# A hybrid decoder step: recurrent tiles convolved in one piece or in thirds

**Profile.** The page is one execution under the profiler, slowest core; times in us unless marked ns, Lnnn a source line. Parts: engine busy times, 40 slices in busy tenths (PEclk is TensorE's granted clock), DMA queues, the critical chain, the costliest instruction groups (busy, mean ns, idle before and its releaser), DMA issues.

```text
span 488.9 us, 7901 instructions; the slowest of 8 cores (478.4 to 488.9 us)
## 1 busy us (share of the span) xinstructions
PE 460.0 (94%) x3214; PEld 434.6 (89%) x3214; DVE 282.3 (58%) x517; ACT 210.0 (43%) x344; POOL 91.6 (19%) x53
## 2 busy tenths in 40 slices
PE   7799998889999999999999999998999999999882
PEld 6788778889999999999999999997999999999872
DVE  2244334143185285676659558547869659668384
ACT  3465522041121342221223222127786786875942
POOL 0153310001120111110110101040541421430200
PEclk9599999899999999999999999999999999999999
DMA  7998629995262432102202202302253232132301
GB/s 166 328 308 283 207 85 309 327 300 180 52 235 87 130 131 86 54 34 86 85 4 86 87 4 83 123 19 86 57 217 105 73 104 97 59 114 99 130 3 44
DMA packets 20203, 61.94 MB, mean 127 GB/s; under 512 B 3912, under 2 KB 5576, under 8 KB 19656
## 3 DMA queue, kind: packets, MB, share of 16 engines
q1 hardware_dynamic: 20168, 61.44, 38.9%
HBM read 57.68 MB, written 3.76 MB: 126 GB/s over the span
## 4 chain that ended last, share of the span: by engine, by line
PE 82%; DMA 5%; ACT 4%; DVE 3%; SPq 2%; POOL 1%; issue 1%; POOLq 0%; ACTq 0%; DVEq 0%
PE bank L531 19%; PE bank L533 18%; PE bank L532 18%; PE bank L548 13%; DMA wraw<-in_w_stream 5%; PE bank L786 3%; PE bank L711 2%; ACT r_tva L1017 2%; PE bank L776 1%; POOL wlo L511 1%; DVE r_tva L1441 1%; PE bank L803 1%; PE bank L827 1%; PE bank L678 1%; PE bank L628 1%
## 5 line engine op out<-in xcount | busy, mean ns | idle before, releaser
L531 PE MATMUL bank<-xs,whi 128*128 128x344 f32 (+1 forms) x432 | 140.3, 325 | 0.4 <-ACT r_tva L1017 0.3
L532 PE MATMUL bank<-xs,whi 128*128 128x344 f32 (+1 forms) x432 | 137.6, 319 | 0.0
L533 PE MATMUL bank<-xs,wlo 128*128 128x344 f32 (+1 forms) x432 | 137.4, 318 | 0.0
L511 POOL TENSOR_TENSOR wlo<-wraw,whi 128x1024 fp32r<-128x1024 f32 x26 | 63.6, 2445 | 253.7 <-ACT whi L845 253.7
L531 PEld LDWEIGHTS bank<-xs,whi 128*128 128x128 f32 x432 | 81.2, 188 | 1.7 <-issue 1.3
L533 PEld LDWEIGHTS bank<-xs,wlo 128*128 128x128 f32 x432 | 81.2, 188 | 0.0
L532 PEld LDWEIGHTS bank<-xs,whi 128*128 128x128 f32 x432 | 81.2, 188 | 0.0
L548 PE MATMUL bank<-x_own,wraw 128*128 128x132 f32 (+1 forms) x544 | 69.3, 283 | 4.4 <-DMA wraw<-in_w_stream 3.0
L548 PEld LDWEIGHTS bank<-x_own,wraw 128*128 128x128 f32 x544 | 65.7, 194 | 7.7 <-issue 4.0
L1092 DVE SCALAR_TENSOR_TENSOR cy<-xpad,c_par,cy 128x1031 f32<-128x1031 f32 x30 | 42.9, 1430 | 1.1
L864 ACT ACTIVATE xpad<-bank 128x344 f32<-128x344 f32 x36 | 16.4, 455 | 62.0 <-PE bank L533 61.9
(11 more groups left out here) (279 smaller groups left out, 770.7 us busy)
## 6 DMA issues: line engine op xcount, KB each, us to landing
wraw<-in_w_stream SPq DMA_DIRECT2D x91, 512.0 KB, 4.1
x_raw<-in_xT SPq DMA_DIRECT2D x8, 514.0 KB, 10.5
m_raw<-in_memT SPq DMA_DIRECT2D x4, 256.0 KB, 9.2
ck<-in_cache_k SPq DMA_DIRECT2D x1, 1024.0 KB, 6.6
cv<-in_cache_v SPq DMA_DIRECT2D x1, 1024.0 KB, 13.1
out_mem_kT<-kT SPq DMA_DIRECT2D x1, 1024.0 KB, 16.7
out_mem_v<-vm SPq DMA_DIRECT2D x1, 1024.0 KB, 10.2
w_rg<-in_w_rg SPq DMA_DIRECT2D x8, 128.0 KB, 3.1
```

The source lines that it names most:

```text
L511: nc.gpsimd.tensor_tensor(wlo[:, n % SLOTS, :], wraw[:, n % SLOTS, :], whi[:, hi_slot(n), :].bitcast(F32), ALU.subtract).then_inc(lo_pool, 1)
L531: mm(out, lh, rh, start=first, stop=False, skip_group_check=skip)
L532: mm(out, lh, rl, start=False, stop=False, skip_group_check=skip)
L533: return mm(out, ll, rh, start=False, stop=last, skip_group_check=skip)
```

**Starting point.**

| what | value |
| --- | --- |
| time, median of 3 runs | 491.55 us (490.96 to 515.5) |
| profiled execution's own time, its span on the slowest core | 490.87 us, 488.9 us |
| PE busy | 460.0 us (94%) |
| DVE, ACT, POOL busy | 282.3, 210.0, 91.6 us |
| chain that ended last, by engine | PE 82%, DMA 5%, ACT 4%, DVE 3% |
| PE busy and granted clock from 8 to 12 us | 1.86 of 4 us, 1.00 |
| the same from 12 to 30 us | 13.64 of 18 us, 0.72 |
| the same from 375 to 390 us (R tiles) | 14.86 of 15 us, 1.00 |
| ACT, DVE busy from 375 to 390 us | 12.43, 10.18 us |
| table loads of ACT from 330 us on | L1036 x8, L985 x6, L1017, L1025 and L995 once each, 1.28 us each |
| copy of a third to xpad (L864), tanh of a gate's third (L1017, two to a third) | 0.45, 0.545 us |
| chain from 5.04 to 14.79 us | DMA of the second weight unit, 9.75 us |

**Task.**

```python
proj = xf @ w_in
rg_u = causal_conv(rg_x, rg_buf, rg_conv_w, rg_conv_b)          # width 4
r = sigmoid(rg_u @ w_a + b_a); i = sigmoid(rg_u @ w_i + b_i)    # 8 blocks of 128 x 128
log_a = -8 * r * softplus(-lam); a = exp(log_a)
h = scan(a, sqrt(-expm1(2 * log_a)) * (i * rg_u))               # h[t] = a[t] h[t-1] + b[t]
rg_out = h * silu(rg_gate)
# beside it: ssd_out (Mamba-2, chunked scan, gated RMSNorm) and xa_out (cross-attention to 256 memory tokens)
mix = concat([rg_out, ssd_out, xa_out]) @ w_out
y = layer_norm(alpha * xf + mix)
```

**Change tried.** The R tiles from the third one on are convolved in thirds as they come (RCA, RCB, RCC), their high parts are made in thirds (GHA, GHB, GHC), and the gates GT and GU stand in the tile's own stretch, GV in the next. GT, GU and GV take their banks from the turns of the small products. VectorE's part of FB goes to FC. Beside it the x tiles are loaded, split and used for DT eight units later, in the V stage, and 13 small parameter transfers become two, as packed arrays.

```diff
-        s += [("DT", (t - 3) // 2)] if t % 2 and t > 1 else []
+        s += [("DT", t - NT - 1)] if t > NT else []
...
+    s += [("R", 2), ("RA", 2), ("OS", 0), ("GT", 1), ("FB", 0), ("FC", 0), ("RM", 2), ("GU", 1), ("GV", 1)]
     for i in range(2, NT):
-        first, middle, end, copy = thirds("R", i)
-        s += [first, ("GH", i - 1), middle, ("FB", i - 2), end, ("GS", i - 1), copy, ("FC", i - 2), ("RCV", i), ("GT", i - 1), ("G", i),
-              ("GU", i - 1)]
-        s += [("OS", i - 2)] if i == 2 else []
-        s += [("GV", i - 1)] + ([("GH", 7)] if i == 7 else []) + [("FA", i - 1), ("OR", i - 2)]
-    s += [("OS", 1), ("GT", 7), ("GU", 7), ("GV", 7), ("GS", 7), ("FB", 6), ("OS", 2), ("FA", 7), ("FC", 6), ("OS", 3), ("FB", 7),
-          ("OS", 4), ("OR", 6), ("FC", 7), ("OS", 5), ("OS", 6), ("OS", 7), ("OR", 7), ("LN", 0)]
+        s += [("R", i), ("RA", i), ("GV", i - 1), ("RM", i)] if i > 2 else []
+        s += [("RCA", i), ("GHA", i), ("FA", i - 1), ("G", i), ("RB", i), ("GS", i), ("GT", i), ("RL", i), ("RCB", i), ("GHB", i),
+              ("FB", i - 1), ("OR", i - 2), ("GU", i), ("RX", i), ("RCC", i), ("FC", i - 1), ("GHC", i)]
+    s += [("OS", 1), ("OS", 2), ("GV", 7), ("FA", 7), ("OS", 3), ("OS", 4), ("FB", 7), ("FC", 7), ("OS", 5), ("OR", 6), ("OS", 6),
+          ("OS", 7), ("OR", 7), ("LN", 0)]
...
-RING_TURNS = dict(P=1, PM=1, PL=1, R=1, RM=1, RL=1, GT=2, GU=2, GV=2)
+RING_TURNS = dict(P=1, PM=1, PL=1, R=1, RM=1, RL=1)
...
-                if n < 2 * NT and n % 2:
-                    load_x(n // 2)
...
+                if NT - 1 <= n < 2 * NT - 1:
+                    load_x(n - NT + 1)
...
+                elif kind in ("RCA", "RCB", "RCC"):
+
+                    part = "ABC".index(kind[2])
+                    c0, c1 = CONV_THIRDS[part]
+                    x, y, par_i = xpad[:, (i + NG + NT) % 2, :], cy[:, i % 2, :], r_par[:, i, :]
+                    dve.wait_ge(*emptied(("R", "RM", "RL")[part], i, 0))
...
+                    convolve(y, x, c0, c1, par_i, par_i[:, 4:5], (rg_conv, 1))
...
-                elif kind == "FB":
+                elif kind == "FC":
                     cols = slice(K1, PADW)
                     r_th, r_v, r_a = (r_tva[i % 2][:, j] for j in range(3))
                     dve.wait_ge(rg_root, i + 1)
```

More of the change, by code:

```diff
@@ L21 @@
 from contextlib import ExitStack
+from itertools import accumulate
 import concourse.bass as bass
@@ L54 @@
 G0 = K1 - 1
+CONV_THIRDS = ((K1, 346), (346, 690), (690, PADW))
 GATE_THIRDS = ((G0, 346), (346, 690), (690, PADW))
@@ L67 @@
 AHEAD = 5
+PAR = tuple(accumulate((0, NT * 8, XBC * 5, 3, 5, P, P, P)))
+LATE = tuple(accumulate((0, NT * K1, NT, XBC * K1, NT * 2, NT * 2, NC)))
 IN_SHAPES = dict(
     xT=(P, NT, T), memT=(P, NT, NM), w_stream=(None, P, UNIT), w_dt=(P, NT, 32),
[L71 to L75, removed]
+    w_rg=(P, NT, 2, P), par=(P, PAR[-1]), late=(P, LATE[-1]),
+    h0T=(P, D), cache_k=(P, NT, NM), cache_v=(P, 2, D), c_mask=(P, P), c_smask=(DS, DS),
 )
@@ L110, in make_schedule @@
                                ("BC", 0), ("EA", 1), ("EA", 2), ("CV", 2), ("OX", 6), ("OX", 7)]
-    for t in range(NT + 1):
-        first, middle, end, copy = thirds("P", 3 + t) if t < NT - 1 else thirds("R", t - NT + 1)
-        s += [first] + ([("ST", t - 1)] if t else []) + [middle] + ([("S", 2 + t)] if t < NT else [("GH", 0)])
+    for t in range(NT - 1):
+        first, middle, end, copy = thirds("P", 3 + t)
+        s += [first] + ([("ST", t - 1)] if t else []) + [middle, ("S", 2 + t)]
@@ L115, in make_schedule @@
         s += [("ZS", t - 1)] if t else []
-        s += [end] + ([("YO", t - 1)] if t else []) + ([("STS", t // 4 - 1)] if t and t % 4 == 0 else []) + ([("Z", t), ("XT", t)] if t < NT else []) + [copy]
+        s += [end] + ([("YO", t - 1)] if t else []) + ([("STS", 0)] if t == 4 else []) + [("Z", t), ("XT", t), copy]
         s += [("SQ", t - 1)] if t else []
-        s += [] if t < NT else [("RMS", 1), ("GT", 0), ("G", 1), ("GU", 0), ("GS", 0), ("GV", 0)]
-        s += [("BC", t + 1)] if t < 3 else [("RMS", 0)] if t == 4 else [("G", 0)] if t == 7 else []
@@ L120, in make_schedule @@
-        s += [("CV", 3 + t) if t < NT - 1 else ("RCV", t - NT + 1)]
-    s += [("FA", 0)]
-    for i in range(2, NT):
-        first, middle, end, copy = thirds("R", i)
-        s += [first, ("GH", i - 1), middle, ("FB", i - 2), end, ("GS", i - 1), copy, ("FC", i - 2), ("RCV", i), ("GT", i - 1), ("G", i),
-              ("GU", i - 1)]
-        s += [("OS", i - 2)] if i == 2 else []
-        s += [("GV", i - 1)] + ([("GH", 7)] if i == 7 else []) + [("FA", i - 1), ("OR", i - 2)]
-    s += [("OS", 1), ("GT", 7), ("GU", 7), ("GV", 7), ("GS", 7), ("FB", 6), ("OS", 2), ("FA", 7), ("FC", 6), ("OS", 3), ("FB", 7),
-          ("OS", 4), ("OR", 6), ("FC", 7), ("OS", 5), ("OS", 6), ("OS", 7), ("OR", 7), ("LN", 0)]
+        s += [("BC", t + 1)] if t < 3 else [("RMS", 0)] if t == 4 else []
@@ new lines, in make_schedule @@
+        s += [("CV", 3 + t)]
+    s += [("R", 0), ("ST", 6), ("RM", 0), ("RA", 0), ("S", 9), ("ZS", 6), ("RL", 0), ("RB", 0), ("YO", 6), ("Z", 7), ("XT", 7),
+          ("RX", 0), ("SQ", 6), ("G", 0), ("RCV", 0)]
+    s += [("R", 1), ("ST", 7), ("RM", 1), ("RA", 1), ("GH", 0), ("ZS", 7), ("GS", 0), ("RL", 1), ("RB", 1), ("YO", 7), ("STS", 1), ("RX", 1),
+          ("SQ", 7), ("RMS", 1), ("GT", 0), ("G", 1), ("GU", 0), ("GS", 1), ("GV", 0), ("RCV", 1), ("FA", 0), ("GH", 1)]
+    s += [("R", 2), ("RA", 2), ("OS", 0), ("GT", 1), ("FB", 0), ("FC", 0), ("RM", 2), ("GU", 1), ("GV", 1)]
@@ L137 @@
 GROUPED = ("Q", "XG", "OX")
-RING_TURNS = dict(P=1, PM=1, PL=1, R=1, RM=1, RL=1, GT=2, GU=2, GV=2)
+RING_TURNS = dict(P=1, PM=1, PL=1, R=1, RM=1, RL=1)
 MISC_TURNS = dict(K=1, C=1, Z=1, G=1, AS=1, BS=1, AT=1, BPT=1, AO=1, BO=1, BOT=1, BT=2, CB=1, DTG=1, DTT=2, SMP=1,
-                  BC=1, EA=1, XT=3, ST=1, STS=1, YO=1, RMS=1, LN=2)
+                  BC=1, EA=1, GT=2, GU=2, GV=2, XT=3, ST=1, STS=1, YO=1, RMS=1, LN=2)
 def ends_group(i):
@@ L165, in plan @@
             ring += 1
-        few = few or kind == "FA"
+        few = few or (kind, i) == ("RMS", 1)
         group = kind in GROUPED and i % 3 == 0
@@ L194, with part_number @@
 GATES = [s for s in SCHEDULE if s[0] in ("Z", "G")]
+PARTS = [(i, p) for i in range(NT) for p in range(3 if i > 1 else 1)]
+def part_number(i, p):
+    return PARTS.index((i, p if i > 1 else 0)) + 1
 def split_due(n):
@@ L244, in hybrid_step @@
         res = sb(top, "res", [P, NT, OT])
-        ident, mean_w = sb(top, "ident", [P, P]), sb(top, "mean_w", [P, P])
+        par, late = sb(top, "par", [P, PAR[-1]]), sb(top, "late", [P, LATE[-1]])
+        r_par, c_par, d_hp, d_valid, ident, d_later, d_pick = (par[:, a:z] for a, z in zip(PAR, PAR[1:]))
+        r_state, r_h0, c_state, chan, lnp, keep = (late[:, a:z] for a, z in zip(LATE, LATE[1:]))
+        r_par, c_par = r_par.rearrange("p (t c) -> p t c", c=8), c_par.rearrange("p (t c) -> p t c", c=5)
+        r_state, c_state = r_state.rearrange("p (t c) -> p t c", c=K1), c_state.rearrange("p (t c) -> p t c", c=K1)
+        chan, lnp = chan.rearrange("p (t c) -> p t c", c=2), lnp.rearrange("p (t c) -> p t c", c=2)
+        mean_w = sb(top, "mean_w", [P, P])
         ones = sb(top, "ones", [P, P])
         eps = sb(top, "eps", [P, 1])
-        r_par, r_der, r_tmp = sb(top, "r_par", [P, NT, 8]), sb(top, "r_der", [P, 3, NT]), sb(top, "r_tmp", [P, 4, NT])
-        r_state, r_h0 = sb(top, "r_state", [P, NT, K1]), sb(top, "r_h0", [P, NT])
+        r_der, r_tmp = sb(top, "r_der", [P, 3, NT]), sb(top, "r_tmp", [P, 4, NT])
         r_edge, r_last = sb(top, "r_edge", [P, NT, 2 * K1]), sb(top, "r_last", [P, NT, 2])
-        c_par, c_state = sb(top, "c_par", [P, XBC, 5]), sb(top, "c_state", [P, XBC, K1])
         c_edge = sb(top, "c_edge", [P, XBC, 2 * K1])
[L253 to L256, removed]
+        one_r, pick_r = sb(top, "one_r", [P, P], F32R), sb(top, "pick_r", [P, P], F32R)
         d_part, d_sel, d_tile = sb(top, "d_part", [P, OT]), sb(top, "d_sel", [P, NH]), sb(top, "d_tile", [P, NT])
@@ L436, in _ @@
                 kind, i = ORDER[n]
-                if n < 2 * NT and n % 2:
-                    load_x(n // 2)
-                if n == 1:
+                if n == 4:
                     sp.dma_start(d_w[:], A["w_dt"]).then_inc(dw_in, 16)
[L441 to L445, removed]
+                if n == 5:
+                    sp.dma_start(par[:], A["par"]).then_inc(par_in, 16)
+                if NT - 1 <= n < 2 * NT - 1:
+                    load_x(n - NT + 1)
                 if kind == "XG" and i == 2:
-                    for dst, src in ((r_state[:], A["rg_state"]), (r_h0[:], A["rg_h0"]), (c_state[:], A["ssd_state"]),
-                                     (chan[:], A["chan_par"]), (lnp[:], A["ln"]), (keep[:], A["c_keep"])):
-                        sp.dma_start(dst, src).then_inc(late_in, 16)
+                    sp.dma_start(late[:], A["late"]).then_inc(late_in, 16)
```

(83 more changed lines are left out.)

**Forecast.** The prediction took TensorE to set the recurrent tiles' pace before, and a ring of stages across engines, about 23.5 us a tile, after. Its terms, 24 - 8 - 4 + 5 = 17, took 491.5 to about 508 us, range 492 to 522.

**Effect.** The kernel now needs 7.9% more time.

The changed kernel took 530.37 us (median of 4 runs, 529.94 to 531.03), the kernel before 491.25 us; the ratio is 1.0793, with a 95% interval of 1.0772 to 1.0814. It is slower by about 39 us. The profiled execution took 530.11 us, its span is 528.3 us.

The account below looks back on a forecast made before the run.

Parts of the forecast that it names:

- the direction: Whole kernel: slower than 491.5 us; chance 0.68 for slower by over 2%, 0.20 for within 2%.
- The ring through the two engines: Recurrent tiles from the third on: stages one behind the other take about 23.5 us a tile, 4.8 more than TensorE's 18.7.
- Five turns of the ring: Recurrent tiles: over five intervals from one tile to the next, the change adds 24 us.
- The third tile: Start of the changed order: this tile begins with VectorE late, behind FC of the first, plus 5 us.
- Given back at the end: Last tile's last copy to its output product: gates nearly done, some 21 us instead of 29.5, minus 8.
- The head of the kernel: Kernel start: x no longer competes with weights TensorE waits for (9.75 us of DMA, clock 0.72), minus 4 us.
- The strongest way to the other side: Recurrent tiles: ring closes at TensorE's pace, only head and tail savings stay, 480 us; faster by over 2%: 0.12.

Follow-up runs that it names:

- the early half alone: The kernel before, with only the x tiles, DT and packed parameters of the change, recurrent tiles as they were: ratio 1.000 (0.9976 to 1.0025).
- the thirds alone: The changed kernel with gates a tile later, gate banks and silu as before, keeping x tiles, packed parameters and thirds: 492.31 and 491.59 us.

**Why the prediction was wrong: the direction and the ring held, the way into the ring was far too small.**

The prediction was 508 us with a range to 522, and the time was 530.4 us. The main cause of the outcome is that the change puts a tile's gates, and the recurrence stages of the tile just before it, into one stretch of the common list, between the convolution of one third and the next. Getting into this order costs 21.8 us once, at the third tile. After it ScalarE and VectorE wait for each other in a closed ring: 24.7 us a tile, where TensorE needs 18.7. With only two entries of the list moved and all work kept, the ratio fell from 1.079 to 1.054. With the gates and the recurrence put back in their old order, but the thirds and the shared banks kept, the third tile's copies were 5.9 us apart instead of 28.0. With the banks and the silu's place put back too, the kernel took 492.3 us and a tile 18.7 us.

- **The ring through the two engines.** The prediction added up one turn, of convolutions, high parts, recurrence, table loads and tanh, to 23.5 us a tile. Right in kind, and near in size: 24.7 us were measured. From the fourth tile to the seventh its chain holds only ScalarE and VectorE. Errors of both signs are in the sum. The thirds cost about 0.35 us more each than the 1.9 us taken (0.45 and three steps in 1.8 us), and the multiplication into mix took 2.28 us instead of 0.29, since GpSimd was at work on a weight unit's low part (4.37 us). The product before the scan was cheaper, 1.23 instead of 2.2 us. With that GpSimd work moved, a tile took 23.6 us and the ratio was 1.068.
- **Five turns of the ring, forecast at plus 24.** Measured plus 27.6, from the third tile's last copy to the eighth's.
- **The third tile, forecast to begin late by plus 5.** This is the step that failed: it is plus 21.8. Its first third is copied at 343.98 us, as before, but its last third 28.0 us later instead of 6.2. The prediction counted the ring between one tile and the next and gave the first tile in it only a late start. But that tile has no free passage either. Its last copy stands behind the second tile's GT, GU and GV, that tile's FA and FB, its own GT and GU, and four table loads; before, only the first tile's root with two table loads stood there. This way goes also through GpSimd (5.1 us) and TensorE (10.4 us), which the prediction left out of the ring. Without the table loads it was 23.9 us, on another chip. The work pulled forward is paid once on entry, and given back only at the end.
- **Given back at the end, forecast at minus 8**, as the last tile's gates are nearly done when its last third is copied. Right: minus 9.9. From that copy to its output product it took 19.6 instead of 29.5 us.
- **The head of the kernel, forecast at minus 4**, as x tiles no longer compete with the first weights. Wrong: nothing. The first FA starts at 339.3 instead of 339.0 us, and with the early half alone the ratio was 1.000. The second weight unit's transfer took 10.17 us (before 9.75) though no x tile was issued behind it, and the clock from 12 to 30 us was again 0.72.
- **The strongest way to the other side**, that waits and table loads overlap and the ring closes at TensorE's pace, didn't come: the order in the list was the order on the engines.

The terms as measured, 27.6 + 21.8 - 9.9 + 0, make 39.5 us; those of the prediction, 24 + 5 - 8 - 4, made 17. Of the 22.5 us between them, 16.8 are the third tile.

One thing stays open. The shared banks can cost time by themselves: in the kernel with the old order and these banks, its silu behind GU, TensorE waited 21.4 us for a bank that the silu held, and a tile took 23.6 us. The changed kernel has that wait once, with 1.3 us, and its chain has no bank in it. But no run has the changed kernel's order with the old banks, so a share of the banks in the 24.7 us is ruled out by the chain alone and not by a run.

TensorE's lower clock in this stretch (0.89 from 375 to 390 us) goes with its gaps. No matmul is in the chain of the ring, so it costs nothing there, and it returned to 1.00 with the pace of 18.7 us. In the third tile's way it does count: from 362.00 to 365.13 us eleven matmuls of that chain took 0.29 us each, where the ones behind them took 0.16, an estimate from these rows of 1.4 us. What it adds in the last tiles wasn't measured by itself.

Two places of the Trainium skill bear on terms of this ring. The Trainium skill, "SBUF — State Buffer", section "Who interferes with whom", says that a VectorE instruction with two inputs in SBUF and a GpSimd instruction that reads SBUF exclude each other, the first one holding the port to its end. The trace agrees: mix, which reads r_tva and gate, ended at 406.22 us, just behind GpSimd's step at 406.08, and both were about 2 us shorter once they no longer met. The Trainium skill, "ScalarE: Activation LUTs", section "What ACT_TABLE_LOAD costs", gives 1.28 us for a load and 1.38 us of drain beside it. Here the load took 1.28 us, and the root began 0.01 us behind its end (416.84 + 1.28 and 418.13), so the measurement decides: a load costs 1.28 us in this chain.

**What to carry to other kernels.**

Where every engine walks through one common list, look for rings: write down, for one period, what each engine must finish before the next entry, follow it until it comes back to its start, and compare that sum with the busiest engine's period. Moving a stage nearer to its producer shortens the tail once, but it can take away the distance that kept the engines apart. Count the first period on entry as well, along its own chain; here it was more than half of the loss (21.8 of 39.4 us).

A wait named in the profile is only the last link. TensorE waited 29.6 us for GpSimd, and making GpSimd's part for the gate weights earlier gave nothing (ratio 1.082 beside 1.079): GpSimd itself had waited 80.6 us for ScalarE, and ScalarE 49.5 us for VectorE.

**What the runs showed of the hardware that was not expected.**

- A multiplication of 128 x 128 elements on VectorE took 2.28 us instead of 0.29 while GpSimd had a subtraction of 128 x 1024 under way, and GpSimd's took 4.37 instead of 2.37 us as VectorE's scan ran before it. Moved apart, both fell back. It costs only at a place where the chain of waits passes: in the ring a tile became 1.1 us shorter by the move.
- More work on VectorE cost nothing in the old order: with the thirds alone VectorE's work rose from 10.18 to 13.29 us in a window of 15, and the tile stayed at 18.7 us.
- Thirteen small parameter transfers made into two, and 4 MB of x tiles issued later, gave nothing: that half of the change alone had the ratio 1.000 (0.9976 to 1.0025).
